# Output panels inside the differential layer's last head, mLSTM's second panel ahead of the transposes, and GpSimd splits in alternating quarters

## What was changed

Three things change.

1. Differential layer: in steps 35 to 38 output panels 0 to 3 are multiplied over k-tiles 0 to 5 into `pc`, and VectorE adds them to `x` one step later. After the last head come panel 4 whole, the rest panel (k-tiles 6 and 7 of panels 0 to 3), then panels 5, 6 and 7, in the code that the GQA layers use. SyncE and GpSimd take the panels in between the modulation panels.
2. mLSTM's `head_a`: the second panel is multiplied ahead of the transposes of `bd`, the third ahead of the product that makes `gm`, the fourth behind it. GpSimd no longer waits for the normalised activations before it splits the second panel.
3. `split`: the cast of a panel is made in quarters, and each remainder quarter is issued one quarter behind its cast.

`FIRST_SLOT` shifts which slot each layer begins with.

```diff
@@ out_slots @@
             s = FIRST_SLOT[layer] + PANELS[kind]
-            if kind == "diff":
-                return [((s + i) % SPL, (i,)) for i in range(KT)]
-            return [((s + EARLY + i) % SPL, panels) for i, panels in enumerate(GQ_OUT)]
+            return [((s + EARLY + i) % SPL, panels) for i, panels in enumerate(OUT)]
...
-        FIRST_SLOT = (0, 2, 0, 2)
+        FIRST_SLOT = (2, 1, 0, 2)
@@ mlstm_pool @@
             for n in range(MH * MB):
-                if n == 1:
-                    pool.wait_ge(h_ready, 2 * KT * 3)
                 split(n % 2)
@@ mlstm_pe, head_a @@
                 if h == 0:
                     project(0, ready=h_ready, freed_by=xm_copied)
+                project(1, freed_by=xm_copied)
+                if h == 0:
                     pe.wait_ge(m_in, 16 * 10)
                 pe.wait_ge(*seen(bd_ready))
...
-                project(1, freed_by=xm_copied)
+                project(0, freed_by=xm_copied)
                 b = buffer(gm_ready)
...
-                for s in (0, 1):
-                    project(s, freed_by=xm_copied)
+                project(1, freed_by=xm_copied)
                 if h + 1 < MH:
                     project(0, freed_by=xm_copied)
@@ mlstm_dve, head_a @@
-                use(False)
-                for n, w in ((0, 8), (8, 4)):
-                    b, full = use()
-                    dve.wait_ge(*full)
-                    dve.tensor_copy(bdt[:, n:n + w, :], ...).then_inc(bt_ready, 1)
                 for blk in range(MB):
-                    if blk:
-                        use(False)
+                    use(False)
+                    if blk == 1:
+                        for n, w in ((0, 8), (8, 4)):
+                            b, full = use()
+                            dve.wait_ge(*full)
+                            dve.tensor_copy(bdt[:, n:n + w, :], ...).then_inc(bt_ready, 1)
                     dve.wait_ge(*seen(xm_copied))
-                    if blk == 1:
+                    if blk == 2:
@@ sync, differential layer, last head @@
-                            for m in range(16, 22):
-                                mod_item(m)
-                            item(wo, 0)
-                            mod_item(22)
-                            mod_item(23)
-                            item(wo, P)
+                            for m, i in ((16, 0), (None, 1), (18, 2), (20, 3), (22, None)):
+                                if i is None:
+                                    item(wo, EARLY * P)
+                                if m is not None:
+                                    mod_item(m)
+                                    mod_item(m + 1)
+                                if i is not None:
+                                    item(wo, i * P)
+                            rest_item(wo)
@@ gpsimd, split @@
-                pool.tensor_copy(wh[:, s], raw[:, r]).then_inc(pool_step, 1)
-                pool.wait_ge(*seen(pool_step))
+                rounded = []
                 for k in range(0, KT, 2):
-                    ins = pool.tensor_tensor(wl[:, s, k:k + 2], raw[:, r, k:k + 2], wh[:, s, k:k + 2].bitcast(F32), ALU.subtract)
-                ins.then_inc(w_full[s], 1)
+                    pool.tensor_copy(wh[:, s, k:k + 2], raw[:, r, k:k + 2]).then_inc(pool_step, 1)
+                    rounded.append(seen(pool_step))
+                    if k:
+                        pool.wait_ge(*rounded[-2])
+                        pool.tensor_tensor(wl[:, s, k - 2:k], raw[:, r, k - 2:k], wh[:, s, k - 2:k].bitcast(F32), ALU.subtract)
+                pool.wait_ge(*rounded[-1])
+                pool.tensor_tensor(wl[:, s, KT - 2:KT], ...).then_inc(w_full[s], 1)
@@ tensor @@
+            def early_open():
+
+                seen(raw_full[ring()], 32)
+                early_slot[0] = wring()
+                pe.wait_ge(*seen(w_full[early_slot[0]]))
+                pe.wait_ge(*seen.at(y_ready, EARLY_KT))
@@ attention_out @@
-                if kinds[layer] == "diff":
-                    for sl in outs_open[1:-1]:
-                        project(sl, yh, yl, freed_by=x_ready)
-                    last_panel(outs_open[-1], yh, yl)
-                    outs_open.clear()
-                    return
@@ tensor, differential layer, behind the mods of step n @@
+                    if h + 1 == NH and qt < EARLY:
+                        early_open()
+                        for half in range(2):
+                            for _ in early_mms(half):
+                                pass
@@ vector, differential layer, end of step n @@
+                    if last and qt:
+                        for half in range(2):
+                            early_gated(1, qt - 1, half)
```

More of the change, by code:

```diff
@@ L426, in build @@
         PANELS = {"gqa": 5 * GQ_KV, "diff": 4 * NH}
-        FIRST_SLOT = (0, 2, 0, 2)
+        FIRST_SLOT = (2, 1, 0, 2)
         EARLY, EARLY_KT = 4, 6
-        GQ_OUT = ((4,), (0, 1, 2, 3), (5,), (6,), (7,))
-        LAST_ORDER = [i for panels in GQ_OUT for i in panels]
+        OUT = ((4,), (0, 1, 2, 3), (5,), (6,), (7,))
+        LAST_ORDER = [i for panels in OUT for i in panels]
         def totals(kind, layer):
@@ L904, in head_a @@
                     act.copy(xm_at(blk, P, T), acc[b][:, AO + P:AO + T]).then_inc(xm_copied, 1)
-                    if blk == 0:
+                    if blk == 1:
                         use(), use()
-                    if blk == 1:
+                    if blk == 2:
                         use()
@@ L1144, in head_a @@
                     bds(0)
-                use(False)
-                for n, w in ((0, 8), (8, 4)):
-                    b, full = use()
-                    dve.wait_ge(*full)
-                    dve.tensor_copy(bdt[:, n:n + w, :], acc[b][:, 0:w * P].rearrange("p (a c) -> p a c", c=P)).then_inc(bt_ready, 1)
-                for blk in range(MB):
-                    if blk:
-                        use(False)
+                for blk in range(MB):
+                    use(False)
+                    if blk == 1:
+                        for n, w in ((0, 8), (8, 4)):
+                            b, full = use()
+                            dve.wait_ge(*full)
+                            dve.tensor_copy(bdt[:, n:n + w, :], acc[b][:, 0:w * P].rearrange("p (a c) -> p a c", c=P)).then_inc(bt_ready, 1)
                     dve.wait_ge(*seen(xm_copied))
-                    if blk == 1:
+                    if blk == 2:
                         b, full = use()
@@ L1430, in _, with rest_item @@
                 ring, wring = Turns(RAW), Turns(SPL, FIRST_SLOT[layer])
+                def rest_item(wo):
+                    slot = ring()
+                    panel(slot, [(raw[:, slot, 4 * k:4 * k + 4, :],
+                                  wo[(EARLY_KT + k) * P:(EARLY_KT + k + 1) * P, 0:EARLY * P].rearrange("p (i c) -> p i c", c=P))
+                                 for k in range(2)], [w_full[wring()]] * RAW)
                 def mod_item(m):
@@ L1526, in _ @@
                     continue
-                for i in range(2 if kind == "diff" else EARLY + 1, KT):
+                for i in range(EARLY + 1, KT):
                     whole(ring(), wo, i * P, [w_full[wring()]] * RAW)
@@ L1549, in split @@
                 pool.tensor_tensor(idle[:, :], eps[:, 0:1], eps[:, 0:1], ALU.add)
-                pool.tensor_copy(wh[:, s], raw[:, r]).then_inc(pool_step, 1)
-                pool.wait_ge(*seen(pool_step))
+                rounded = []
                 for k in range(0, KT, 2):
-                    ins = pool.tensor_tensor(wl[:, s, k:k + 2], raw[:, r, k:k + 2], wh[:, s, k:k + 2].bitcast(F32), ALU.subtract)
-                ins.then_inc(w_full[s], 1)
+                    pool.tensor_copy(wh[:, s, k:k + 2], raw[:, r, k:k + 2]).then_inc(pool_step, 1)
[4 more added lines that the diff above has]
+                pool.wait_ge(*rounded[-1])
+                pool.tensor_tensor(wl[:, s, KT - 2:KT], raw[:, r, KT - 2:KT], wh[:, s, KT - 2:KT].bitcast(F32), ALU.subtract).then_inc(w_full[s], 1)
                 seen.lend(("w", s), done[s], times)
@@ L1596, in _ @@
                         mod_item()
[L1597 to L1603, removed]
+                    for m, i in ((16, 0), (None, 1), (18, 2), (20, 3), (22, None)):
+                        if i is None:
+                            split(ring(), wring())
+                        if m is not None:
+                            mod_item()
+                            mod_item()
+                        if i is not None:
+                            split(ring(), wring(), [early_done] * SPL, 2)
+                    split(ring(), wring(), proj_done, EARLY)
+                for i in range(EARLY + 1, KT):
                     split(ring(), wring())
@@ L1989, in attention_out @@
                 final = layer + 1 == DEPTH
-                for i in range(2 if kinds[layer] == "diff" else EARLY + 1, KT):
+                for i in range(EARLY + 1, KT):
                     out_panel()
```

(14 more changed lines are left out.)

## The program it belongs to

```python
def diff_attention(q, k, v, lam):                  # 8 heads, two softmax maps each
    s = jnp.einsum('bqhjd,bkhjd->bhjqk', qb, k).astype(jnp.float32) * scale
    p = jax.nn.softmax(s, axis=-1)
    a = (p[:, :, 0] - lam * p[:, :, 1]).astype(v.dtype)
    return jnp.einsum('bhqk,bkhe->bqhe', a, v)
...
    o = rms_norm(o, subln_g) * (1.0 - lam_init)
    return (o.reshape(B, S, -1) * jax.nn.silu(z)) @ w_out      # 1024 x 1024

def mlstm_mixer(h, ...):
    x_m, z = jnp.split(h @ w_in, 2, axis=-1)       # 1024 x 4096
    x_c = jax.nn.silu(short_conv(x_m, conv_w, conv_b))
    q = headwise(x_c, w_q)                         # blocks of 4 x 4
    k = headwise(x_c, w_k)
    v = headwise(x_m, w_v)
    g_in = jnp.concatenate([q, k, v], axis=-1)
    g_f = g_in @ w_gf + b_gf
    ...
```

## Where the time went without the edit

| | |
|---|---|
| time, median of 3 | 2177.76 us (2173.09 to 2180.71) |
| profiled execution | 2180.25 us, span 2178.5 us |
| granted TensorE clock, mean | 0.961 |
| TensorE busy | 2021.1 us (93%) |
| VectorE, ScalarE, GpSimd busy | 1114.4 (51%), 803.8 (37%), 653.9 us (30%) |
| chain that ended last | PE 77%, DVE 8%, ACT 7%, DMA 4%, issue 2%, POOL 0% |
| GpSimd cast of a panel (L1550) | x146, mean 1047 ns |
| GpSimd quarter of the remainder (L1553) | x584, mean 831 ns |
| L1639's first product, idle before | 18.7 us, of it 13.2 released by POOL L1553 |

### Its profile

One profiled execution on the slowest core, in us unless ns is written; L12 is line 12 of the kernel. 1 busy time (PEld: TensorE's weight loads), 2 busy tenths in 40 slices (PEclk: granted clock), 3 DMA queues, 4 the chain that ended last, 5 costly groups with the idle time before them and its releaser, 6 DMA issues.

```text
span 2178.5 us, 35475 instructions
## 1 busy us (share of the span) xinstructions
PE 2021.1 (93%) x14168; PEld 1742.8 (80%) x14168; DVE 1114.4 (51%) x2333; ACT 803.8 (37%) x1824; POOL 653.9 (30%) x884
## 2 busy tenths in 40 slices
PE   6999999989999997969979999999998889999997
PEld 4788888878988895968956868688787878888887
DVE  5476675663454453476544234242152365776764
ACT  5355564233444343031132232223321024655542
POOL 1233222542444322435410110201212654232332
PEclk8899999989999998979979999999999889999999
DMA  9112213412232223134222334324245322011111
GB/s 342 51 47 80 62 41 91 137 49 82 79 93 73 64 66 112 44 53 155 88 63 73 88 107 120 108 73 113 82 141 100 104 75 60 4 51 53 41 40 49
DMA packets 302865, 182.60 MB, mean 84 GB/s; under 512 B 59621, under 2 KB 276974, under 8 KB 302702
## 3 DMA queue, kind: packets, MB, share of 16 engines
q1 hardware_dynamic: 284436, 159.44, 25.1%
q10 hardware_dynamic: 18266, 20.90, 3.9%
HBM read 154.56 MB, written 25.74 MB: 83 GB/s over the span
## 4 chain that ended last, share of the span: by engine, by line
PE 77%; DVE 8%; ACT 7%; DMA 4%; issue 2%; SPq 1%; ACTq 1%; POOL 0%; DVEq 0%; POOLq 0%
PE pc L1713 21%; PE acc L1639 10%; PE acc L728 6%; PE acc L1835 4%; PE acc L1824 4%; PE pc L783 3%; PE acc L718 3%; PE pt L1846 3%; PE pt L728 3%; PE acc L2076 2%; PE acc L2088 2%; DMA out_mlstm_n<-amat 1%; PE acc L672 1%; PE acc L1667 1%; PE pt L2096 1%
## 5 line engine op out<-in xcount | busy, mean ns | idle before, releaser
L1549 POOL TENSOR_TENSOR idle<-eps 128x1 f32<-128x1 f32 x146 | 43.5, 298 | 1458.8 <-PE pc L783 297.5
L1553 POOL TENSOR_TENSOR wl<-raw,wh 128x256 fp32r<-128x256 f32 x584 | 467.2, 831 | 11.7
L1713 PE MATMUL pc<-hh,wh 128*128 128x320 f32 x1152 | 381.0, 331 | 15.8 <-DVE hl L2743 7.7
L1713 PE MATMUL pc<-hl,wh 128*128 128x320 f32 x1152 | 363.0, 315 | 0.0
L1713 PE MATMUL pc<-hh,wl 128*128 128x320 f32 x1152 | 362.8, 315 | 0.0
L1713 PEld LDWEIGHTS pc<-hh,wh 128*128 128x128 f32 x1152 | 222.5, 193 | 28.0 <-issue 16.2
L1713 PEld LDWEIGHTS pc<-hl,wh 128*128 128x128 f32 x1152 | 223.7, 194 | 0.2 <-issue 0.2
L1713 PEld LDWEIGHTS pc<-hh,wl 128*128 128x128 f32 x1152 | 222.7, 193 | 0.0
L1550 POOL CAST wh<-raw 128x1024 fp32r<-128x1024 f32 x146 | 152.8, 1047 | 0.3
L2367 ACT COPY ht<-pt 128x512 f32<-128x512 f32 (+1 forms) x160 | 76.2, 525 | 191.3 <-PE pt L1846 191.3
L2850 DVE TENSOR_REDUCE gst<-acc 128x1 f32<-128x640 f32 (+1 forms) x160 | 113.3, 708 | 2.8 <-PE acc L1824 2.6
(11 more groups left out here) (399 smaller groups left out, 4428.2 us busy)
## 6 DMA issues: line engine op xcount, KB each, us to landing
raw<-in_w_mod SPq DMA_DIRECT2D x144, 256.0 KB, 3.4
raw<-in_gqa_w_in SPq DMA_DIRECT2D x80, 256.0 KB, 3.5
raw<-in_diff_w_in SPq DMA_DIRECT2D x64, 256.0 KB, 3.7
raw<-in_mlstm_w_in SPq DMA_DIRECT2D x64, 256.0 KB, 3.3
raw<-in_gqa_w_out SPq DMA_DIRECT2D x36, 256.0 KB, 3.3
praw<-in_w_mod SPq DMA_DIRECT2D x32, 256.0 KB, 9.6
out_mlstm_C<-amat ACTq DMA_DIRECT2D x16, 512.0 KB, 7.1
raw<-in_mlstm_w_out SPq DMA_DIRECT2D x32, 256.0 KB, 3.2
```

The costliest lines, as they stand in the source:

```text
L1553: ins = pool.tensor_tensor(wl[:, s, k:k + 2], raw[:, r, k:k + 2], wh[:, s, k:k + 2].bitcast(F32), ALU.subtract)
L1713: ins = pe.matmul(pc[:, c:c + 320], w[:, sl, kt, :], h[:, kt, t:t + 320], start=kt == 0 and n == 0, stop=kt == KT - 1 and n == 2)
```

## Measured

The edit hardly moved the run time (-0.19%).

| | before | with the change |
|---|---|---|
| median | 2179.4 us (20 runs, 2173.09 to 2186.43) | 2175.9 us (20 runs, 2170.09 to 2179.52) |
| ratio | | 0.9981, 95% interval 0.9973 to 0.9989 |
| profiled span | 2178.5 us | 2175.0 us |
| mean granted clock | 0.961 | 0.961 |
| TensorE busy | 2021.1 us | 2024.0 us |

The change makes the kernel about 4 us faster, 0.19%. The forecast was 18 us.

The account below looks back on a forecast made before the run. The prediction took TensorE to bound the kernel nearly everywhere; 11 us (differential layer) + 7 + 1 (mLSTM) - 1 (casts, second split) = 18 us faster gave 2160 us, range 2150 to 2170.

Parts of the forecast that it names:

- What bounds it, and the size of what moves: Whole kernel: TensorE bounds it nearly everywhere but idles in the differential layer's last head; 21.1 us of matmuls leave the output.
- The early panels' cost in the head: Differential layer's last head: about 20 us could be filled, so the head ends some 10 us later.
- The prediction's own slow case: Last head: unready early panels hold up TensorE four times 8 us, head grows over 30 us, 2186 us; slower 0.04.
- The weights: Last head: each early panel needs a load and GpSimd split first; first and fourth come late by 3 to 5 us each.
- The mLSTM order: mLSTM layer: second panel fits into TensorE's idling during bd, 7 us gained, at most 1 us more in later heads.
- up to 1 us: mLSTM layer's start: loss from the second panel's split running beside VectorE's normalisation, up to 1 us.
- The quartered casts: GpSimd's panel splits: three more starts of perhaps 0.1 us per panel, 0 to 1 us lost.
- The sum: Whole kernel: 11 + 7 + 1 - 1 = 18 us gained, which gives 2160 us.
- the first term: Differential layer: head some 10 us later, output 21 us shorter, so 11 us gained.

## Afterwards

### Why the prediction was wrong

**What bounds it, and the size of what moves: right.** The prediction said that TensorE idles in the differential layer's last head and that 144 matmuls, 21.1 us, could leave the output behind it. The output stretch shrank from 64.1 to 41.2 us, by 22.9.

**The early panels' cost in the head: this is the step that failed.** The prediction filled some 20 us of idle time in the last head and let the head end only 10 us later. It ended 29.6 us later (74.8 us in place of 45.2), more than the 21.1 us that were moved into it, so nothing was hidden at all: TensorE's idle time there even grew, from 11.7 to 20.1 us. (Room for 20 us was there at full clock alone: before, TensorE was busy 33.5 of the head's 45.2 us, at a mean clock of 0.78.) The main cause is the order in two in-order queues. An early panel is one of the four output panels whose product was moved into the head. VectorE's add of it frees the PSUM half that the next one writes. The change issues that add behind the combination of the step's two softmax maps, and the combination waits for ScalarE's exponentials. TensorE takes the early panel behind those very scores and ahead of the next values and scores. So each early panel after the first ran after the step's exponentials in place of beside them, and the next step's scores ran after the panel. By the trace TensorE waited 3.25, 4.17 and 2.53 us for the add. With the add issued ahead of the combination these waits were zero, the head shrank by 7.0 us, and the kernel's ratio to before went from 0.9981 to 0.9928 (0.9906 to 0.9950). The prediction's own slow case had the head over 30 us longer, which is near the 29.6 measured, but by waits of 8 us for each panel's weights; those were 5.3 us in all, and the add's 9.9.

The Trainium skill states the rule, in PSUM — Partial Sum Buffer, section Engine vs sequencer instructions: the queues of ScalarE, VectorE and GpSimd are strictly first in, first out, and matmuls start and complete in program order. The trace agrees: the add followed the combination at once (837.05 and 1.25 us, then 838.30), although the product that it adds had ended 8 us before.

**The weights: seen, and too small.** The prediction had the first and the fourth panel late by 3 to 5 us each. The first was, by 5.3 us. The fourth was hidden behind the add's wait and came out, with 4.2 us, once that was gone. SyncE loads it behind two modulation panels, whose slots come free only when TensorE has summed the two before them, one step earlier. With the add ahead these sums ended at 850.7 us, the load landed at 860.8, and the split was ready at 865.7, 4.2 us after TensorE was:

```profile
854.82 5.94 DMA raw<-in_diff_w_out
...
865.74 7.53 PE pc L1748 x36
```
With the differential part alone and the add ahead, the waits for the split were 8.3 us and the kernel took as long as before (1.0000, 0.9989 to 1.0012). With the whole change, the add ahead and the output panels loaded ahead of the modulation panels, the head fell to 57.5 us, 12.2 over before: near the 10 that were forecast for the change itself. Head and output together then took 9.4 us less than before, where the forecast was 11, and the kernel had 0.9904 (0.9889 to 0.9918) against 0.9961 (0.9947 to 0.9974) for the change without its differential part. So what was forecast for this part can be had, but not in the order of the change.

**The clock: not counted.** An early panel was priced at 5.28 us, full clock. Behind idle time it ran partly at the lower of the two levels, 1.2 GHz in place of 2.4: the four took 7.29, 7.75, 7.83 and 6.94 us in the change, 29.8 in all in place of 21.1, at granted clocks of 0.73, 0.68 and 0.67 for the first three. With add and loads ahead they took 6.40, 6.33, 5.52 and 5.52, 23.8 in all. So of the 17.3 us by which the head shrank between those two kernels, 6 are the clock and 15.2 the waits gone; against them stand a new wait of 1.7 for a modulation panel and one for the scaled output of the seventh head that grew from 2.2 to 3.2 us, which leaves 18.5, 1.2 too many. The Trainium skill describes it in TensorE: Matmul & The Clock Gate, section What's actually happening: the array's clock is passed or halved by how busy TensorE has been of late. The traces agree in the head: the panels right behind waits of 2.5 to 5.3 us are the slow ones, and the three that followed no wait of over 1 us, one with the add ahead and two with add and loads ahead, took 5.35, 5.52 and 5.52 us.

**The mLSTM order: right in mechanism, size not settled.** The forecast was 7 to 8 us, 7 of them from a panel multiplied while VectorE makes the block-diagonal weights bd. Alone the order gave 0.9977 (0.9962 to 0.9992), 5.0 us with bounds of 1.7 and 8.3. The second panel ran while VectorE made bd, as forecast, and the layer's first half was 9.0 us shorter in the trace; of it 2.4 came from the three inner heads (35.8 us each in place of 36.6), for which at most 1 us had been counted. In its second half, which the order doesn't touch, the same matmuls then took 6.8 us more at a granted clock of 0.96 in place of 0.97, and that took some of it back in this execution; what sets the clock there stays open. A further price is in the normalisation: GpSimd's split of the second panel is no longer held back, and VectorE came to bd 26.3 us after the normalisation's start, in the kernel before 24.0 us, against the "up to 1 us" that was counted. GpSimd was busy 9.3 us of that time in place of 5.4, and VectorE 25.7 in place of 23.0. All five kernels with this order show 26.1 to 26.3 us, the three without it 23.9 to 24.0.

**The quartered casts: wrong sign.** GpSimd's cast of a panel was cut into four, which was counted as 0 to 1 us lost; alone it gave 0.9984 (0.9968 to 0.9999), 3.5 us. The cost that was seen is real: GpSimd's busy time a panel rose from 4.48 to 4.94 us (653.9 us over 146 panels, 725.7 over 147). What was missed is VectorE, most of whose operation stands still while a long cast runs beside it. The scaling of 128x640 probabilities took 1056 ns in the mean before and 920 ns with quarters, and the one beside a cast 1.60 us, in place of 0.95. The Trainium skill has this in SBUF — State Buffer, section SBUF: two separate sides: VectorE, for an operation with two inputs in SBUF, and GpSimd take a shared port pair by an exclusive lock for the whole instruction. The traces agree but for a part of the operation. It takes 0.88 us with nothing beside it. Begun 0.12 us into a cast of 1.03 it took 1.60, and 0.12 us into a quarter of 0.39 it took 0.95: both times it ended 0.68 us after the cast, so that about 0.2 us of it ran beside the cast. Of the 128 such operations before, 14 took 1.59 to 1.60 us. TensorE's six waits for what followed, 3.1 us, are gone in every kernel with quarters. The interval of the 3.5 us runs from 0.2 to 7, so these 3.1 fit it; that nothing else adds to it isn't shown.

**The sum.** The three parts of the change are worth about +4.4 us (differential part, from 0.9981 against 0.9961), -5.0 and -3.5 us by their own runs, together -4.1 us, which is what the whole change measured (0.9981). The first is itself the difference between the whole change and the other two parts together (0.9961), so what the sum shows is that these two add up: 0.9977 times 0.9984 is 0.9961. The forecast had -11, -7 to -8 and 0 to +1. The outcome was missed because of the 15 us in the first term, and there because of the add's place, of the load order and of the clock that fell with the idling.

### What to carry to other kernels

When work is put into the gaps of a latency-bound chain, follow the release of its buffer, too: the instruction that frees it must stand in its engine's queue ahead of whatever waits for the chain, or the filler only lengthens the chain. Then do the same for its weights, whose place in the load order decides when they come. Fillers that arrive late cost twice, by the wait and by the slower clock behind it. And where GpSimd is idle most of the time, as here with 30% busy, a long GpSimd instruction beside a busy VectorE is worth cutting, even if GpSimd gets slower by it.

### What was not expected of the hardware

In the mLSTM layer's first half each of the three inner heads took 36.6 us before and 35.8 with the mLSTM order alone, at a granted clock of 1.00. In the kernels with quartered casts most of them took 37.3. The timeline of the whole change shows why: in the middle of a stretch in which TensorE has no gap, matmul pairs take 0.73 us for about 3.6 us, and then 0.46 again.

```profile
1007.35 0.45 PE L1649 MATMUL acc<-hl,wh 128*128 128x320 f32 x2
...
1008.01 0.73 PE L1649 MATMUL acc<-hh,wh 128*128 128x320 f32 x2
1008.54 0.73 PE L1649 MATMUL acc<-hl,wh 128*128 128x320 f32 x2
...
1011.52 0.46 PE L1649 MATMUL acc<-hl,wh 128*128 128x320 f32 x2
```

The granted clock of that head was 0.95. It costs some 1.5 us a head. Of the 15 inner heads in the five traces with quarters, 13 have this drop (clock 0.95), and two have none (35.8 us, clock 1.00). Of the nine in the three traces without quarters one has it: the third, with the differential part alone and the add ahead, took 38.1 us at 0.96, with the same slow pairs and the same waits as its neighbours of 36.6. So the quarters don't cause the drop by themselves, though it comes far more often with them, and nothing was run that would tell why. Over all executions the mean granted clock was 0.9587 with the quarters alone (12 runs) and 0.9621 before (28 runs); with the whole change, add and loads ahead, it was 0.9635 (4 runs).

With the second half of that layer, above, this is the clock falling where TensorE did not idle more than before, or hardly more. A change that leaves all waits as they were can still be paid in clock.
